# Moving the grid heads' values and output round trip from GpSimd's DMA queue to SyncE's

## The chip, the cores and the metric

The kernel runs on one core of a Trainium2 chip. The metric is the device time of one execution in microseconds (us), median of three runs. The core's engines work from separate instruction streams and meet at semaphores: TensorE (PE, with its weight loads as PEld) multiplies matrices, VectorE (DVE) and ScalarE (ACT) work on elements, GpSimd (POOL) and SyncE (SP) here do almost nothing but issue DMAs. Each DMA increments a semaphore when it has landed.

## The reference

A two-layer encoder on 1024 tokens of width 1024, in float32. Each layer has 16 heads of 64 in three kinds, then an output projection and a squared-ReLU MLP:

```python
for l in range(DEPTH):
    proj = rms_norm(x, g_mix[l]) @ w_in[l]
    o_a = dense_attention(qa, ka, kva[..., QK_NOPE:])          # 6 heads, low-rank q and kv, RoPE
    o_b = dilated_sliding_attention(rope(q), rope(k), v)       # 6 heads, three dilated bands
    o_c = neighbourhood_attention(qc, kc, vc, rpb[l])          # 4 heads on a 16 x 64 grid
    mixed = concat(rms_norm(o_a), rms_norm(o_b), rms_norm(o_c))
    x = x + mixed @ w_out[l]
    x = x + square(relu(rms_norm(x, g_mlp[l]) @ w_mlp_in[l])) @ w_mlp_out[l]
return rms_norm(x, g_final)
```

In the neighbourhood attention (the C or grid heads) the tokens form a grid of 16 rows by 64 columns; a query sees 8 x 16 positions around it, with a learned bias for each relative position.

## The kernel before

All matrix products keep float32 precision by splitting operands into a high and a low part. Per layer the stages are: projections of all heads, whose results go to DRAM (`feats` for queries and keys, `values` for values, each with both parts); attention; output projection; MLP. Attention is the stage that the change touches.

Attention runs the heads in the order A0 C0 A1 C1 A2 C2 A3 C3 A4 A5 B0 ... B5, numbered n = 0 to 15 (`HEADS`). Each head has 8 items of 128 queries. For an item TensorE computes scores into PSUM (`scores`, L1306, and L1297 for C), VectorE adds the bias and finds the maximum (L1052 for C), ScalarE takes the exponential (L799), TensorE transposes the probabilities (`turns`, L1320), ScalarE and VectorE split them into parts, and TensorE multiplies by the values (`weigh`, L1352, L1345 for C). Four items make a block; its product is finished by `merge` (L1362) and scaled by VectorE (L1083), into `O` for A and B and into `oC` for C. TensorE runs this as one written pipeline: transposes of an item stand two steps behind its scores, the product and the merge up to thirteen items behind. So the last output of head n is written while head n + 2 is already computing.

A head's inputs sit in one of two buffers, `head[n % 2]`: features in the first 4096 words, values behind them. The features of head n (six DMAs of 256 KB, for A four more RoPE quarters, L449) may be loaded when the scores of head n - 2 in that buffer are done; the values when the product of head n - 2 is done. For A and B the values are one DMA (L458). For C they are gathered in grid order by 16 DMAs of 64 KB (L587). A C head also has a bias table in two halves of 768 KB, `biasC[0]` for its first four items and `biasC[1]` for its last four (L427).

A C head's output is in grid order. It is brought into token order through DRAM: `park_grid` writes the eight tiles of `oC` to `grid_out` (L597), `read_grid` reads them back into `O` (L605).

Two queues issue these DMAs, each in its written order, and an issuing engine that waits for a semaphore holds everything behind it. SyncE's `load_head` issues features, both bias halves and A's and B's values. GpSimd issues C's values, waits for the output of the C head before, parks it, waits for the parks and reads back.

Of the kernel before, what the change touches and what calls it, by code (L numbers as in the profile page):

```python
# [5 lines left out]
P = 128  # L6
# [4 lines left out]
HD = 64  # L11
HA, HB, HC = 6, 6, 4
NH = HA + HB + HC
QL, KVL, RA = 256, 128, 32
GRID_W = 64
# [52 lines left out]
CKR, CKC = 12, 32  # L68
# [3 lines left out]
def c_cols(cb):  # L72
    return min(max(16 * cb - 8, 0), GRID_W - CKC)
# [7 lines left out]
HEADS = []  # L81
# [6 lines left out]
NB = NI // 4  # L88
# [101 lines left out]
ACCS = [e for e in EVENTS if e[0] == "acc"] + OUT_TILES  # L190
# [4 lines left out]
def job_end(job):  # L195

    return max(n for n, e in enumerate(ACCS) if JOB_OF.get(e[1], e[1]) == job) + 1
# [6 lines left out]
NTS = 3  # L204
# [14 lines left out]
def encoder(nc, x_in, wstream, gains, lat_gains, cos_in, sin_in, bias_b, bias_c, ident_in, pair_in, out):  # L219
# [69 lines left out]
    with ctx:  # L289
        ps = ctx.enter_context(nc.psum_tensor("ps", [P, 8, 512], f32))  # L290

        def sem(name):
            return ctx.enter_context(nc.semaphore(name))
# [21 lines left out]
        tab_in, kr_in = sem("tab_in"), sem("kr_in")  # L315
        head_in = [sem(f"head_in{k}") for k in range(2)]
        value_in = [sem(f"value_in{k}") for k in range(2)]
        grid_v_in, grid_parked, grid_back = sem("grid_v_in"), sem("grid_parked"), sem("grid_back")
        biasc_in = [sem(f"biasc_in{k}") for k in range(2)]
        s_done, mx_ready, p_ready = sem("s_done"), sem("mx_ready"), sem("p_ready")  # L320
        t_done, t_hi, t_lo = sem("t_done"), sem("t_hi"), sem("t_lo")
# [11 lines left out]
        def hold(eng):  # L333

            eng.sem_inc(passed, 1)
# [24 lines left out]
        def words(ap):  # L360

            return ap.bitcast(f32)
# [22 lines left out]
        def _(sp):  # L385
# [28 lines left out]
            def load_head(l, n):  # L414

                kind, h = HEADS[n]
                load_features(l, n)
                if kind == "C":
                    load_bias(l, 2 * (h - HA - HB))
                    load_bias(l, 2 * (h - HA - HB) + 1)  # L420
                else:
                    load_values(l, n)

            def load_bias(l, nc_half):
                if nc_half >= 2:
                    sp.wait_ge(mx_ready, l * NI + GRID_ITEM0[nc_half // 2 - 1] + 4 * (nc_half % 2) + 4)
                sp.dma_start(biasC[nc_half % 2][:, :, :], bias_c[l, nc_half // 2, nc_half % 2])\  # L427
                  .then_inc(biasc_in[nc_half % 2], 16)
# [23 lines left out]
            def load_values(l, n):  # L452
                kind, h = HEADS[n]
                k = n % 2
                hb = words(head[k][:, :])
                if n >= 2:
                    sp.wait_ge(pv_done, l * NB + 2 * (n - 1))
                sp.dma_start(hb[:, 4096:5120].rearrange("p (t d) -> p t d", d=P),  # L458
                             values[:, h * P:(h + 1) * P].rearrange("(t p) d -> p t d", p=P))\
                  .then_inc(value_in[k], 16)  # L460

            def stores_done(l):

# [108 lines left out]
        @block.gpsimd  # L572
        def _(pool):

            pool.memset(eps[:, :], EPS).then_inc(eps_set, 1)

            def load_grid_values(l, n):

                h, k = HEADS[n][1], n % 2
                if n >= 2:  # L580
                    pool.wait_ge(pv_done, l * NB + 2 * (n - 1))
                grid = values.rearrange("(r c) d -> r c d", c=GRID_W)
                for cb in range(4):
                    for rr in range(4):
                        dst = words(head[k][32 * rr:32 * rr + 32, 3072 + 512 * cb:3072 + 512 * (cb + 1)])
                        src = grid[rr:rr + 13:4, c_cols(cb):c_cols(cb) + CKC, h * P:(h + 1) * P]
                        pool.dma_start(dst.rearrange("c (g d) -> c g d", d=P),  # L587
                                       src.rearrange("g c d -> c g d")).then_inc(grid_v_in, 16)

            def park_grid(l, n):  # L590

                k = HEADS[n][1] - HA - HB
                pool.wait_ge(o_ready, l * NB + 2 * n + 2)
                rows = grid_out[k].rearrange("(f r c) d -> f r c d", f=2, c=GRID_W)
                for t in range(8):
                    cb, hf = t // 2, t % 2
                    pool.dma_start(rows[hf, :, 16 * cb:16 * cb + 16, :], oC[k % 2][:, t, :])\  # L597
                        .then_inc(grid_parked, 16)

            def read_grid(l, n):  # L600

                h = HEADS[n][1]
                k = h - HA - HB
                pool.wait_ge(grid_parked, (l * HC + k + 1) * 8 * 16)
                pool.dma_start(O[:, :, h * HD:(h + 1) * HD], grid_out[k].rearrange("(t p) d -> p t d", p=P))\  # L605
                    .then_inc(grid_back, 16)

            for l in range(DEPTH):
                for vt, e in enumerate(VSTAGED):
                    k = vt % 2  # L610
                    pool.wait_ge(acc_free_dve, l * DVE_FREE_N + frees_before(ACCS.index(e) + 1, False))
                    hold(pool)
                    h0, nh = {"uv": (0, HA), "bv": (HA, HB), "cv": (HA + HB, HC)}[e[1]]
                    pool.dma_start(values[e[2] * P:(e[2] + 1) * P, h0 * P:(h0 + nh) * P],
                                   words(vst[:, k, 0:nh, :].rearrange("p h d -> p (h d)"))).then_inc(vst_out[k], 16)
                pool.wait_ge(acc_done, l * len(ACCS) + job_end("cv"))
                hold(pool)
                for k in range(NTS):
                    pool.wait_ge(tst_out[k], (l + 1) * 16 * TST_N[k])
                    hold(pool)  # L620
                for k in range(2):
                    pool.wait_ge(vst_out[k], (l + 1) * 16 * (len(VSTAGED) // 2))
                    hold(pool)
                grids = [n for n in range(NH) if HEADS[n][0] == "C"]
                for n in grids:
                    load_grid_values(l, n)
                    if n > grids[0]:
                        park_grid(l, n - 2)
                        read_grid(l, n - 2)
                park_grid(l, grids[-1])  # L630
                read_grid(l, grids[-1])


        @block.scalar
        def _(act):
# [552 lines left out]
        def _(pe):  # L1188
# [50 lines left out]
            for l in range(DEPTH):  # L1239
# [84 lines left out]
                def weigh(b, part):  # L1324

                    kind, h, q = ITEMS[4 * b]
                    hb = head[(b // 2) % 2]
                    bank = ps[:, 6 + b % 2, :]
                    if part == 0:
                        pe.wait_ge(t_lo, l * NGR + ITEM_GROUPS[4 * b + 3][-1] + 1)  # L1330
                        n, k = b // 2, b // 2 % 2
                        if kind == "C":
                            pe.wait_ge(grid_v_in, (l * HC + h - HA - HB + 1) * 16 * 16)
                        else:
                            done = sum(kd != "C" for kd, _ in HEADS[k:n + 1:2])
                            pe.wait_ge(value_in[k], (l * VALUE_N[k] + done) * 16)
                        if b >= 2:
                            pe.wait_ge(o_ready, l * NB + b - 1)
                            pe.wait_ge(ot_ready, l * NB + b - 1)
                    if kind == "C":  # L1340
                        c, w = part // 2, part % 2
                        cb = q // 2 + c
                        for n, (g, a, z) in enumerate(((1, 0, 256), (2, 0, 256), (0, 0, 128), (3, 128, 256))):
                            v = hb[:, 3072 + (4 * cb + g) * P:3072 + (4 * cb + g + 1) * P]
                            last = pe.matmul(bank[:, c * 256 + a:c * 256 + z], v,  # L1345
                                             pT[:, b % 2, w, g, c * 256 + a:c * 256 + z],
                                             start=(w == 0 and n == 0), stop=(w == 1 and n == 3),
                                             skip_group_check=True)
                    else:
                        for kt in (2 * part, 2 * part + 1):  # L1350
                            for w in range(2):
                                last = pe.matmul(bank, hb[:, 4096 + kt * P:4096 + (kt + 1) * P],  # L1352
                                                 pT[:, b % 2, w, kt, :], start=(part == 0 and kt == 0 and w == 0),
                                                 stop=(part == 3 and kt == 7 and w == 1))
                    if part == 3:
                        last.then_inc(pv_done, 1)
# [95 lines left out]
TST_N = [sum(stores_of(e) for e in STORED[k::NTS]) for k in range(NTS)]  # L1452
TST_BEFORE = [stores_before(n % NTS, n) for n in range(len(STORED))]
HEAD_DMAS = {"A": 6 + 4, "B": 6, "C": 6}
HEAD_N = [sum(HEAD_DMAS[kd] for kd, _ in HEADS[k::2]) for k in range(2)]
VALUE_N = [sum(kd != "C" for kd, _ in HEADS[k::2]) for k in range(2)]
def turn_of(stg):

    e = STAGED[stg]
# [117 lines left out]
```

## Time and profile before

| | |
|---|---|
| median of 3 runs | 2938.32 us (2937.11 to 2938.68) |
| the profiled execution | 2937.11 us, span 2935.0 us |
| TensorE busy | 2854.4 us, 97% |
| VectorE busy | 1719.8 us, 59% |
| ScalarE busy | 1058.0 us, 36% |
| GpSimd busy | 141.7 us, 5% |
| mean granted clock of TensorE | 0.991 |
| DMA | 285.34 MB, mean 97 GB/s |
| GpSimd waiting for PE L1345 before L587 | 151.9 us in 6 waits |
| GpSimd waiting for VectorE before L597 | 68.8 us in 8 waits |

The span runs from the first to the last instruction; the execution's own time is 2.1 us longer. Engines overlap, so shares don't add up. Attention of layer 0 lies between about 287 and 640 us, that of layer 1 begins at about 1732 us; "landing" is the time from the start of a DMA's issue until its data are there.

### The profile page before, as it was taken

What the parts mean: (1) busy time and instruction counts of PE and PEld (TensorE: products, weight loads), DVE (VectorE), ACT (ScalarE), POOL (GpSimd) and SP (SyncE); (2) the same over time, 40 slices, a digit from 0 to 9 for tenths busy, and PEclk for the clock granted to TensorE, in tenths of its full rate; (3) what the DMA queues carried; (4) which work ended last, traced back from release to release, by engine and by line L of the source; (5) the groups of instructions that cost most, each with busy time, mean ns of one, the idle gap of its engine ahead of it and who ended that gap; (6) DMA issues with size and microseconds to landing.
All of it is one profiled execution on the core that took longest, in us unless ns stands there. A gap on an engine that the chain in (4) does not pass through costs nothing.

```text
span 2935.0 us, 39902 instructions
## 1 busy us (share of the span) xinstructions
PE 2854.4 (97%) x14640; PEld 2439.2 (83%) x14640; DVE 1719.8 (59%) x2998; ACT 1058.0 (36%) x1976; POOL 141.7 (5%) x253
## 2 busy tenths in 40 slices
PE   7999999989999999999999999999899999999998
PEld 7898888878888888888798978888788888888887
DVE  5641777875555455455666337788655455455457
ACT  5332777874311111111244237778632111111113
POOL 0000330000000000000000012300000000000000
PEclk9999999999999999999999999999999999999999
DMA  5656884313111111111146577743221111111111
GB/s 195 183 188 156 199 192 113 88 43 115 43 44 57 43 43 57 43 43 64 45 176 205 168 191 179 178 101 87 67 78 43 43 57 43 43 57 43 43 62 69
DMA packets 182359, 285.34 MB, mean 97 GB/s; under 512 B 48848, under 2 KB 138576, under 8 KB 172496
## 3 DMA queue, kind: packets, MB, share of 16 engines
q1 hardware_dynamic: 171600, 254.16, 29.7%
q0 software_dynamic: 10624, 29.41, 3.6%
q8 instruction: 81, 1.33, 0.2%
q14 instruction: 54, 0.44, 0.1%
HBM read 210.60 MB, written 72.88 MB: 97 GB/s over the span
## 4 chain that ended last, share of the span: by engine, by line
PE 86%; DVE 5%; issue 3%; DMA 3%; ACT 2%; DVEq 1%; SPq 0%; ACTq 0%; POOLq 0%
PE ps L1407 24%; PE ps L1233 20%; PE ps L1422 18%; PE ps L1306 7%; PE ps L1320 6%; PE ps L1352 6%; PE ps L1362 2%; PE ps L1201 1%; DMA biasC<-in_bias_c 1%; DMA values<-vst 1%; PE ps L1270 1%; PE ps L1345 1%; DVE x L1154 1%; DVE hn L908 1%; DVE vbuf L1141 1%
## 5 line engine op out<-in xcount | busy, mean ns | idle before, releaser
L1422 PE MATMUL ps<-w_dn,hid 128*128 128x512 f32 x3072 | 713.6, 391 | 1.4
L1407 PE MATMUL ps<-hT,w_up 128*128 128x512 f32 x3072 | 702.5, 389 | 3.3 <-DVE hT L891 3.3
L1422 PEld LDWEIGHTS ps<-w_dn,hid 128*128 128x128 f32 x3072 | 573.6, 188 | 132.5 <-DVE x L1154 14.0
L1407 PEld LDWEIGHTS ps<-hT,w_up 128*128 128x128 f32 x3072 | 576.2, 188 | 123.1 <-ACT rbuf L841 3.7
L1233 PE MATMUL ps<-ws,hT 128*128 128x384 f32 (+3 forms) x3072 | 607.7, 356 | 3.1 <-issue 1.6
L1233 PEld LDWEIGHTS ps<-ws,hT 128*128 128x128 f32 x3072 | 535.1, 190 | 50.3 <-DVE ws L891 2.7
L1154 DVE TENSOR_TENSOR x<-ps,x 128x512 f32<-128x512 f32 x512 | 342.9, 689 | 223.9 <-PE ps L1422 223.7
L1141 DVE TENSOR_TENSOR vbuf<-rbuf 128x512 f32<-128x512 f32 x128 | 88.6, 692 | 371.0 <-ACT rbuf L841 371.0
L792 ACT ACTIVATE pT<-ps 128x512 fp32r<-128x512 f32 (+1 forms) x448 | 240.5, 582 | 141.5 <-PE ps L1320 139.6
L891 DVE TENSOR_TENSOR pT<-ps,pT 128x512 fp32r<-128x512 f32 (+1 forms) x448 | 281.4, 664 | 6.9 <-ACT pT L792 5.8
L841 ACT ACTIVATE rbuf<-ps 128x512 f32<-128x512 f32 x128 | 76.6, 598 | 553.9 <-PE ps L1407 553.9
L799 ACT ACTIVATE prob<-ps,a_nm 128x1024 f32<-128x1024 f32 (+1 forms) x256 | 252.8, 987 | 35.5 <-DVE a_nm L1056 16.2
L827 ACT ACTIVATE w_dn<-raw 128x2048 fp32r<-128x2048 f32 x32 | 61.3, 1917 | 556.3 <-PE ps L1422 556.3
L1320 PE MATMUL ps<-ident,prob 128*128 128x128 f32 x1728 | 232.2, 273 | 5.9 <-DVE pT L891 3.0
L1306 PE MATMUL ps<-head 128*128 128x512 f32 x768 | 229.6, 400 | 7.1 <-DVEq L1002 5.2
L1320 PEld LDWEIGHTS ps<-ident,prob 128*128 128x128 f32 x1728 | 202.7, 140 | 39.2 <-ACT prob L799 8.3
L1352 PE MATMUL ps<-pT,head 128*128 128x512 f32 x768 | 225.2, 416 | 1.8 <-DVE pT L891 1.8
L1306 PEld LDWEIGHTS ps<-head 128*128 128x128 f32 x768 | 140.4, 190 | 37.1 <-DVEq L1002 6.1
L1352 PEld LDWEIGHTS ps<-pT,head 128*128 128x128 f32 x768 | 131.1, 190 | 20.8 <-DVE pT L891 4.0
L1039 DVE TENSOR_REDUCE a_nm<-ps 128x1 f32<-128x1024 f32 x96 | 117.4, 1223 | 51.1 <-PE ps L1306 48.9
L1044 DVE CUSTOM_DVE_ANT_0 ps<-ps,tabB 128x1024 f32<-128x1024 f32 x96 | 118.1, 1230 | 37.8 <-PE ps L1306 35.8
L1201 PE MATMUL ps<-ident,hn 128*128 128x128 f32 x448 | 70.3, 307 | 40.8 <-DVEq L910 20.5
(85 smaller groups left out, 2140.8 us busy)
## 6 DMA issues: line engine op xcount, KB each, us to landing
raw<-in_wstream SPq DMA_DIRECT2D x76, 1024.0 KB, 4.9
head<-feats SPq DMA_DIRECT2D x192, 256.0 KB, 6.3
feats<-tst SPq DMA_DIRECT2D x128, 192.0 KB, 2.6
values<-vst POOLq DMA_DIRECT2D x32, 384.0 KB, 3.2
head<-values SPq DMA_DIRECT2D x24, 512.0 KB, 4.0
biasC<-in_bias_c SPq DMA_DIRECT2D x16, 768.0 KB, 12.3
raw<-in_wstream SPq DMA_DIRECT2D x12, 768.0 KB, 5.8
x_park<-x SPq DMA_DIRECT2D x16, 512.0 KB, 9.5
```

What stands on the lines that cost most here:

```text
L792: act.activation(pT[:, b % 2, HI, k0:k0 + nk, (it % 4) * P:(it % 4 + 1) * P], ps[:, 4 + g % 2, 0:nk * P].rearrange("p (k s) -> p k s", s=P ...
L799: act.activation(probability(i), score(i), ACT.Exp, bias=a_nm[:, i:i + 1], scale=-1.0 if ITEMS[i][0] == "B" else 1.0, accum_out=a_den[:, i ...
L891: return dve.tensor_tensor(out_lo, full, words(hi), ALU.subtract)
L1044: dve.tensor_tensor_reduce(out=score(i), in0=score(i), in1=tabB[:, 896 - P * q:896 - P * q + SEQ], scale=1.0, scalar=-NEG, op0=ALU.add, op ...
L1141: dve.tensor_tensor(vbuf[:, k % 2, :], rbuf[:, k % 2, :], rbuf[:, k % 2, :], ALU.mult)
L1154: dve.tensor_tensor(x[:, s, cols], ps[:, 2 + m % 4, :], x[:, s, cols], ALU.add)\
L1233: last = pe.matmul(out_, a, b, start=(n == 0), stop=(n == len(mms) - 1))
L1306: last = pe.matmul(ps[:, b0 + kh, :], a, b, start=(k == 0), stop=(k == len(mm) - 1))
L1320: last = pe.transpose(ps[:, 4 + g % 2, j * P:(j + 1) * P], probability(i)[:, c:c + P], ident[:, :])
L1352: last = pe.matmul(bank, hb[:, 4096 + kt * P:4096 + (kt + 1) * P], pT[:, b % 2, w, kt, :], start=(part == 0 and kt == 0 and w == 0), stop= ...
L1407: last = pe.matmul(ps[:, k % 2, :], w_up[0 if first else 1][:, w1, kt, ft * P:(ft + 1) * P], hT[:, w2, kt, sh * 512:(sh + 1) * 512], start ...
L1422: last = pe.matmul(ps[:, 2 + m % 4, :], hid[slot][:, w1, ft, s * P:(s + 1) * P], w_dn[1 if last_group else 0][:, w2, ft, nh * 512:(nh + 1) ...
```

## The change

GpSimd keeps only the stores of the projection stage. Its three functions for the grid heads go to SyncE's queue: the gather of C's values becomes a branch of `load_values`, `park_grid` and `read_grid` are issued from within `load_head`. The C values now count on the semaphore of their buffer, as A's and B's do. GpSimd's waits for the stores at the end of the projections fall away; SyncE already had its own.

```diff
@@ load_head(l, n)
                 load_features(l, n)
+                if n >= 3 and HEADS[n - 3][0] == "C":
+                    read_grid(l, HEADS[n - 3][1] - HA - HB)
                 if kind == "C":
                     load_bias(l, 2 * (h - HA - HB))
+                load_values(l, n)
+                if n >= 2 and HEADS[n - 2][0] == "C":
+                    park_grid(l, n - 2)
+                if kind == "C":
                     load_bias(l, 2 * (h - HA - HB) + 1)
-                else:
-                    load_values(l, n)
+
+            def park_grid(l, n):
+                k = HEADS[n][1] - HA - HB
+                sp.wait_ge(o_ready, l * NB + 2 * n + 2)
+                rows = grid_out[k].rearrange("(f r c) d -> f r c d", f=2, c=GRID_W)
+                for t in range(8):
+                    cb, hf = t // 2, t % 2
+                    sp.dma_start(rows[hf, :, 16 * cb:16 * cb + 16, :], oC[k % 2][:, t, :]).then_inc(grid_parked, 16)
+
+            def read_grid(l, k):
+                h = HA + HB + k
+                sp.wait_ge(grid_parked, (l * HC + k + 1) * 8 * 16)
+                sp.dma_start(O[:, :, h * HD:(h + 1) * HD], grid_out[k].rearrange("(t p) d -> p t d", p=P))\
+                  .then_inc(grid_back, 16)
@@ load_values(l, n)
                 if n >= 2:
                     sp.wait_ge(pv_done, l * NB + 2 * (n - 1))
+                if kind != "C":
...
+                else:
+                    grid = values.rearrange("(r c) d -> r c d", c=GRID_W)
+                    for cb in range(4):
+                        for rr in range(4):
+                            dst = hb[32 * rr:32 * rr + 32, 3072 + 512 * cb:3072 + 512 * (cb + 1)]
+                            src = grid[rr:rr + 13:4, c_cols(cb):c_cols(cb) + CKC, h * P:(h + 1) * P]
+                            sp.dma_start(dst.rearrange("c (g d) -> c g d", d=P),
+                                         src.rearrange("g c d -> c g d")).then_inc(value_in[k], 16)
@@ gpsimd
-                for n in grids:
-                    load_grid_values(l, n)
-                    if n > grids[0]:
-                        park_grid(l, n - 2)
-                        read_grid(l, n - 2)
-                park_grid(l, grids[-1])
-                read_grid(l, grids[-1])
@@ weigh, on TensorE
-                        if kind == "C":
-                            pe.wait_ge(grid_v_in, (l * HC + h - HA - HB + 1) * 16 * 16)
-                        else:
-                            done = sum(kd != "C" for kd, _ in HEADS[k:n + 1:2])
-                            pe.wait_ge(value_in[k], (l * VALUE_N[k] + done) * 16)
+                        done = sum(VALUE_DMAS[kd] for kd, _ in HEADS[k:n + 1:2])
+                        pe.wait_ge(value_in[k], (l * VALUE_N[k] + done) * 16)
@@
+VALUE_DMAS = {"A": 1, "B": 1, "C": 16}
```

SyncE's queue at a grid head after C0, in the kernel before: six feature parts and both bias halves of the grid head, then the features of the A head behind it.

```order
L441 DMA head1_85<-feats 64x1024
L443 DMA head1_85<-feats 64x1024 x2
L441 DMA head1_85<-feats 64x1024
L443 DMA head1_85<-feats 64x1024 x2
L427 DMA biasC0_89<-in_bias_c 128x1536
L427 DMA biasC1_90<-in_bias_c 128x1536
L441 DMA head0_84<-feats 64x1024
L443 DMA head0_84<-feats 64x1024 x2
```

GpSimd's queue beside it, before: values of a grid head, the parks of the grid head before, the read back.

```order
L587 DMA head1_85<-values 32x4x128 x16
L597 DMA grid_out<-oC1_92 8x16x64 x8
L605 DMA O_83<-grid_out 128x8x64
L587 DMA head1_85<-values 32x4x128 x16
L597 DMA grid_out<-oC0_91 8x16x64 x8
```

SyncE's queue at the same place in the changed kernel (its line numbers are the changed kernel's):

```order
L461 DMA head1_85<-feats 64x1024
L463 DMA head1_85<-feats 64x1024 x2
L461 DMA head1_85<-feats 64x1024
L463 DMA head1_85<-feats 64x1024 x2
L447 DMA biasC0_89<-in_bias_c 128x1536
L488 DMA head1_85<-values 32x4x128 x16
L435 DMA grid_out<-oC0_91 8x16x64 x8
L447 DMA biasC1_90<-in_bias_c 128x1536
L461 DMA head0_84<-feats 64x1024
L463 DMA head0_84<-feats 64x1024 x2
```

The 16 values and 8 parks, with the waits ahead of them (for the product of the last head in this buffer, and for the last output of the grid head before), now stand between the two bias halves, and ahead of the next A head's features. At C0 the values stand there too, without parks and without a wait.

## Rows read from the trace of the kernel before

**Rows 1.** Busy time by engine, clock and DMA share while C2 runs.

```profile
core 0: us, PE busy (x) PEld busy (x) DVE busy (x) ACT busy (x) POOL busy (x), PEclk, DMA share, GB/s
390.00:407.00 17.00, 16.91 (x110) 14.66 (x108) 13.41 (x38) 12.47 (x30) 8.76 (x16) 1.00 0.88 193
```

**Rows 2.** GpSimd in order of time around C2 (start, duration, ..., idle before).

```profile
385.28 8.72 POOL L587 DMA_DIRECT2D head<-values  x16 [16.73 <-PE ps L1345]
395.91 4.75 POOL L597 DMA_DIRECT2D grid_out<-oC  x8 [1.91 <-DVE oC L1083]
```

**Rows 3.** VectorE in order of time: the last oC of C1, the fifth item of C2.

```profile
395.19 0.42 DVE L1083 TENSOR_TENSOR oC<-ps,a_rd 128x256 f32<-128x256 f32 x1
...
401.91 0.57 DVE L1052 CUSTOM_DVE_ANT_0 ps<-ps,biasC 128x384 f32<-128x384 f32 x1 [1.19 <-PE ps L1297]
```

**Rows 4.** TensorE in order of time: that item's transposes, A3's first scores.

```profile
404.76 0.49 PE L1320 MATMUL ps<-ident,prob 128*128 128x128 f32 x3
...
407.65 0.68 PE L1306 MATMUL ps<-head 128*128 128x512 f32 x2
```

**Rows 5.** Source line L449 (RoPE quarters) from 385 to 400 us: issues of A3.

```profile
L449 SPq DMA_DIRECT2D head<-feats x4: 421/422/593, 393.3 to 394.9; - x4
...
DMA to landing us min/median/max: 9.3/9.6/10.2
```

**Rows 6.** Source lines L449 (450 to 480 us), L521 and L545 (landing of tabB).

```profile
L449 SPq DMA_DIRECT2D head<-feats x4: 308/422/422, 463.0 to 464.2; - x4
...
DMA to landing us min/median/max: 2.5/2.7/2.9
...
L521 SPq DMA_DIRECT2D feats<-tst x64: 518/634/4433, 229.4 to 1732.7; - x64
...
DMA to landing us min/median/max: 5.3/5.6/5.9
```

**Rows 7.** SyncE in order of time: first and last issues for C1.

```profile
328.22 0.45 SPq L441 DMA_DIRECT2D head<-feats  x1
...
332.29 1.06 SPq L427 DMA_DIRECT2D biasC<-in_bias_c  x2
```

**Rows 8.** Source line L427 (bias halves) from 328 to 345 us.

```profile
DMA to landing us min/median/max: 8.9/9.5/10.1
```

**Rows 9.** SyncE in order of time: first feature part of the first B head.

```profile
467.57 0.45 SPq L441 DMA_DIRECT2D head<-feats  x1
```

**Rows 10.** Source line L443 (key features) from 466 to 480 us.

```profile
L443 SPq DMA_DIRECT2D head<-feats x4: 597/597/597, 468.1 to 470.6; - x4
...
DMA to landing us min/median/max: 4.3/5.4/6.5
```

**Rows 11.** VectorE and TensorE in order of time: C0's first item after its bias.

```profile
315.38 0.57 DVE L1052 CUSTOM_DVE_ANT_0 ps<-ps,biasC 128x384 f32<-128x384 f32 x1 [4.04 <-DMA biasC<-in_bias_c]
...
316.99 1.16 PE L1320 MATMUL ps<-ident,prob 128*128 128x128 f32 x8 [2.03 <-ACT prob L799]
```

**Rows 12.** TensorE in order of time at C0 of layer 1.

```profile
1762.34 1.26 PE L1320 MATMUL ps<-ident,prob 128*128 128x128 f32 x8 [3.03 <-DVE pT L891]
```

**Rows 13.** The stretch behind it, columns as in rows 1.

```profile
1762.00:1768.00 6.00, 5.66 (x25) 4.89 (x26) 4.14 (x11) 3.41 (x8) 0.00 (x0) 0.72 1.01 203
```

**Rows 14.** Waits from 1735 to 1780 us (total, times, longest).

```profile
PE ps L1320 <- DVE pT L891: 3.0, 1, 3.0
...
PE ps L1297 <- DMA head<-feats: 1.0, 1, 1.0
```

**Rows 15.** Source line L449 from 308 to 328 us: RoPE quarters of A1.

```profile
L449 SPq DMA_DIRECT2D head<-feats x4: 417/421/583, 313.1 to 314.6; - x4
...
DMA to landing us min/median/max: 12.1/12.2/12.5
```

**Rows 16.** TensorE in order of time: first scores of A1.

```profile
329.66 0.67 PE L1306 MATMUL ps<-head 128*128 128x512 f32 x2
```

**Rows 17.** GpSimd in order of time: parks of C3.

```profile
474.97 4.72 POOL L597 DMA_DIRECT2D grid_out<-oC  x8 [28.62 <-DVE oC L1083]
```

**Rows 18.** TensorE in order of time: first scores of the first B head.

```profile
497.29 1.08 PE L1306 MATMUL ps<-head 128*128 128x512 f32 x4
```

More of the change, by code:

```diff
@@ L317, in encoder @@
         value_in = [sem(f"value_in{k}") for k in range(2)]
-        grid_v_in, grid_parked, grid_back = sem("grid_v_in"), sem("grid_parked"), sem("grid_back")
+        grid_parked, grid_back = sem("grid_parked"), sem("grid_back")
         biasc_in = [sem(f"biasc_in{k}") for k in range(2)]
@@ L457, in load_values @@
                     sp.wait_ge(pv_done, l * NB + 2 * (n - 1))
-                sp.dma_start(hb[:, 4096:5120].rearrange("p (t d) -> p t d", d=P),
-                             values[:, h * P:(h + 1) * P].rearrange("(t p) d -> p t d", p=P))\
-                  .then_inc(value_in[k], 16)
+                if kind != "C":
+                    sp.dma_start(hb[:, 4096:5120].rearrange("p (t d) -> p t d", d=P),
+                                 values[:, h * P:(h + 1) * P].rearrange("(t p) d -> p t d", p=P))\
+                      .then_inc(value_in[k], 16)
+                else:
[6 more added lines that the diff above has]
+                                         src.rearrange("g c d -> c g d")).then_inc(value_in[k], 16)
             def stores_done(l):
@@ L575, in _ @@
             pool.memset(eps[:, :], EPS).then_inc(eps_set, 1)
[L577 to L606, printed above, removed]
             for l in range(DEPTH):
@@ L615, in _ @@
                                    words(vst[:, k, 0:nh, :].rearrange("p h d -> p (h d)"))).then_inc(vst_out[k], 16)
[L616 to L624, printed above, removed]
-                for n in grids:
-                    load_grid_values(l, n)
-                    if n > grids[0]:
-                        park_grid(l, n - 2)
-                        read_grid(l, n - 2)
-                park_grid(l, grids[-1])
-                read_grid(l, grids[-1])
         @block.scalar
@@ L1454 @@
 HEAD_DMAS = {"A": 6 + 4, "B": 6, "C": 6}
+VALUE_DMAS = {"A": 1, "B": 1, "C": 16}
 HEAD_N = [sum(HEAD_DMAS[kd] for kd, _ in HEADS[k::2]) for k in range(2)]
-VALUE_N = [sum(kd != "C" for kd, _ in HEADS[k::2]) for k in range(2)]
+VALUE_N = [sum(VALUE_DMAS[kd] for kd, _ in HEADS[k::2]) for k in range(2)]
 def turn_of(stg):
```

## The prediction

> **What bounds the kernel now.** I read the page's busy times first (they stand in the profile table above): TensorE computes in 97% of the span, GpSimd in 5%. A share is only an average, so I then cut the attention of layer 0 by heads. Where a grid head runs, TensorE is busy 16.91 of 17.00 us at full clock while the DMA engines are busy 0.88 of the time, at 193 GB/s [rows 1]. So TensorE bounds this stage, and the transfers have little slack. The page's list of waits has long ones on GpSimd, but these are waits of a queue that comes early; freeing GpSimd gives nothing. The question is only whether what SyncE issues still arrives in time. For that I read SyncE's, GpSimd's, VectorE's and TensorE's instructions in order of time around one grid head, then the times to landing by source line.
>
> I take heads A2 and C2 (n = 4, 5) and the next, A3 (n = 6), as the pattern. C1 and C3 stand 39 us to either side with the same spacing, and layer 1 repeats them.
>
> **Around one grid head now.** GpSimd issues the 16 value transfers of C2 at 385.28, when PV of C1 is done, and parks C1 from 395.91 on, when its last oC is written [rows 2]. VectorE writes that oC from 395.19 to 395.61, amid C2's own items, and takes up the first item of C2's second bias half at 401.91 [rows 3]. TensorE transposes that item at 404.76 and begins the scores of A3 at 407.65 [rows 4]. SyncE has issued both bias halves long before, and the last of A3's ten feature transfers at 394.9; that one has landed by 394.9 + 10.2 = 405.1, under 3 us before use [rows 5].
>
> **The change at C1, C2 and C3.** SyncE now does this in one row: C2's features and first bias half as before; a wait for PV of C1 (385.3), 16 value issues; a wait for oC of C1 (395.9), 8 parks; only then the second bias half; then A3's features. Behind the two waits stand the bias half, wanted at 401.9, and the features, wanted at 407.65.
>
> *Values.* SyncE's stores with short rows take 0.634 us in the median, its shortest RoPE issues 0.42 [rows 6]. 16 x 0.65 = 10.4 us ends at 395.7, before oC is ready: nothing at either price, with the wait for oC as cover.
>
> *Parks.* Not seen on SyncE. From below 8 x 0.42 = 3.4 us; from above 9, if one of the eight takes the 4.433 us that such a store once took [rows 6]. I take the median, 8 x 0.634 = 5.1: SyncE is free at 395.9 + 5.1 = 401.0.
>
> *Bias half.* C1's six feature parts and both halves (3.0 MB) were issued from 328.22 on, the last half at some 332.9, landing 10.1 us later at 343.0: 14.8 us in all [rows 7, 8]. Six parts without bias took from 467.57 to 470.6 + 6.5 = 477.1: 9.5 us [rows 9, 10]. So two halves add 5.3 us, one 2.65. A single large load by itself lands in 5.3 to 5.9 us [rows 6]; the half, issued at 401.0, near 406.6. From VectorE's start on a late item to TensorE's transposes of it C0 shows 316.99 - 315.38 = 1.6 us [rows 11]. Transposes then start at 408.3 instead of 404.76, 3.5 us late.
>
> *Features of A3.* The four RoPE quarters alone took from some 463.0 to 464.2 + 2.9 = 467.1, 4.1 us [rows 6]; about half of that is the fixed part that a transfer in a row of others does not pay again, so I add 2.2. 9.5 + 2.65 + 2.2 = 14.4 after 401.0: 415.4 against 407.65, 7.7 us late. Bias and features do not add up: after the bias TensorE works off the remaining items (407.65 - 404.76 = 2.9 us) to 411.2 and stands again until 415.4. The price is the larger delay, 7.7. From below: parks 3.4, RoPE hidden, 395.9 + 3.4 + 12.2 = 411.5, 3.9 us. From above: parks 9, 419.3, 11.6 us.
>
> *Clock.* [...] Here TensorE stands 3.5 and then 4.2 us. I add 1.7 (bounds 0 and 1.7).
>
> A head thus costs 9.4 us. TensorE is full in between, so nothing is made up; nor does the delay grow, since each release of SyncE hangs on TensorE's own progress and moves with it. 3 heads x 2 layers x 9.4 = 56.4 us.
>
> [...]
>
> **C0 and what comes late.** C0's values now go between its two bias halves, without a wait. In layer 1 TensorE stood 1.0 us for C0's features and 3.0 behind its first bias half, while GpSimd's values travelled beside them [rows 14]. Queued behind, they leave the way free: up to 4 us gained a layer. Against it, A1's features come after all of this; in layer 0 they landed by 314.6 + 12.5 = 327.1 for scores at 329.66 [rows 15, 16], so there the gain can be given back. I take -3 in layer 1 and 0 in layer 0, bounds -8 and +6 together.
> After C3 no bias waits. Its parks, from 474.97, push the first B head's features from 467.57 to 480; landed by 490, they are wanted at 497.29: hidden, with 7 us of cover [rows 9, 17, 18]. The read back into O waits on SyncE only after the next features are out, when the parks have landed, and nobody wants O for many heads: 0. The 104 issues that GpSimd loses in a layer were off the path: 0.
>
> **Sum.** 56.4 - 3 = 53.4 on the profiled execution's 2937.11 us (its span 2935.0 and 2.1 around it; the median of the runs is 1.2 higher): 2990.5.
>
> **Rivals.**
> *The features come sooner* (0.17). Short park issues, overlapping transfers, no lost clock: 6 x 3.9 - 3 = 20, so 2957. For it: RoPE alone landed in 2.9 us. Against it: no load of this size was quicker than rows 7 to 10.
> *One queue is slower than two* (0.16). Short rows ahead in SyncE's own queue hold back bias and features, or its issue is held up as it once was: 6 x (11.6 + 1.7) + 6 = 86, so 3023. For it: DMA busy 0.88. Against it: the queue is empty when the parks begin.
> *Not slower, as C0's gain decides* (0.04). If the second bias half lands before 403 and A3's features before 408.6, a head costs under 1 us, and C0's 8 us give 2935.1 or less to 2929.1, about 2932. It decides from 403 on: the earliest free SyncE is at 399.3, and the features would need 9.3 us where I count 14.4.
> *The change doesn't hold the bias up* (0.03). If oC were ready well before 395.9, values and parks would end before 401 and the bias would be in time: 2937. But oC's time is VectorE's row [rows 3], behind TensorE's merge, and nothing moves it forward.
> [...]
>
> **How the numbers follow.** Forecast 0.60 and the rivals as marked. The forecast's own range is 2968 to 3010; the bounds of the neighbours widen it to 2960 to 3014, which leaves out under 2 in 10. Under 0.2% (5.9 us) is no change that these runs can tell: faster 0.02, same 0.04, slower 0.94.
>
> **What would show it.** In the changed profile, three times a layer: SyncE's second bias half issued some 5 us after the last oC; VectorE's bias operation waiting 3 to 5 us for biasC; TensorE's first scores of A2, A3 and A4 standing some 4 us for the features; granted clock below 1 behind that; pairs of heads 48 us apart instead of 39. I am wrong if TensorE stands only once a pair (the features came sooner), if the B heads show a wait for features, or if the pairs keep their 39 us.

## The result and the profile after

| | before | changed |
|---|---|---|
| median | 2937.76 us (4 runs) | 3005.79 us (3001.18 to 3006.33, 4 runs) |
| ratio | | 1.0228, 95% interval 1.021 to 1.0246 |
| span of the profiled execution | 2935.0 us | 3010.9 us |
| mean granted clock | 0.991 | 0.976 |
| first scores of attention to first transposes after it, layer 0 | 655.41 - 287.52 = 367.9 us | 694.01 - 287.17 = 406.8 us |
| the same, layer 1 | 2102.06 - 1732.03 = 370.0 us | 2178.25 - 1774.57 = 403.7 us |

The change makes the kernel 2.3% slower. One execution of those reported below (7660 us, in the kernel with the parks alone on SyncE) stands far apart and is left out of its ratio. Of the 75.9 us that the span grew, the two attentions hold 38.9 + 33.7 = 72.6.

SyncE in order of time around C2 in the changed kernel; these lines answer to [rows 2, 5]:

```profile
399.59 7.47 SPq L488 DMA_DIRECT2D head<-values  x16
410.23 4.96 SPq L435 DMA_DIRECT2D grid_out<-oC  x8
415.24 0.46 SPq L447 DMA_DIRECT2D biasC<-in_bias_c  x1
415.74 0.50 SPq L461 DMA_DIRECT2D head<-feats  x1
...
420.49 2.19 SPq L469 DMA_DIRECT2D head<-feats  x4
...
428.52 3.28 SPq L461 DMA_DIRECT2D head<-feats  x1
```

The 16 values are out in 7.47 us, over 3 us before oC is ready: hidden. Then the parks take 4.96 us, and the second bias half starts at 415.24, 5.0 us after oC.

VectorE and TensorE in order of time behind it [rows 3, 4]:

```profile
423.45 0.57 DVE L1032 CUSTOM_DVE_ANT_0 ps<-ps,biasC 128x384 f32<-128x384 f32 x1 [8.14 <-DMA biasC<-in_bias_c]
```

```profile
418.98 0.52 PE L1277 MATMUL ps<-head 128*128 128x384 f32 x2
425.06 0.90 PE L1300 MATMUL ps<-ident,prob 128*128 128x128 f32 x3 [5.57 <-ACT prob L779]
426.63 1.11 PE L1322 MATMUL ps<-pT,head 128*128 128x256 f32 x4 [0.67 <-DVE pT L871]
...
432.29 1.22 PE L1286 MATMUL ps<-head 128*128 128x512 f32 x2 [0.70 <-DMA head<-feats]
```

VectorE stands 8.14 us for the bias half, TensorE then 5.57 us for the probabilities. What follows then takes 6.5 us, from 425.06 to 431.6, where it took 2.9 before, and A3's first scores wait only 0.70 us more for their features. That small wait still decides, by the landing of the four RoPE quarters at the end of A3's features:

```profile
L469 SPq DMA_DIRECT2D head<-feats x4: 313/419/586, 420.5 to 422.3; - x4
...
DMA to landing us min/median/max: 7.3/7.4/10.0
```

The last of them landed at 422.3 + 10.0 = 432.3 if it is the slowest of the four. Whatever the items before it cost, the scores could not start sooner.

The columns of [rows 1], in the changed kernel, show the clock while those items ran:

```profile
416.00:420.00 4.00, 3.50 (x20) 2.75 (x18) 0.00 (x0) 0.49 (x1) 0.00 (x0) 1.00 0.91 269
420.00:424.00 4.00, 0.00 (x0) 0.00 (x0) 0.55 (x2) 0.00 (x0) 0.00 (x0) 0.91 1.01 216
424.00:432.00 8.00, 5.85 (x24) 5.17 (x24) 4.93 (x18) 4.26 (x12) 0.00 (x0) 0.50 1.10 216
432.00:436.00 4.00, 3.71 (x11) 3.05 (x12) 0.74 (x1) 0.10 (x1) 0.00 (x0) 0.50 0.83 199
436.00:440.00 4.00, 4.00 (x22) 3.47 (x21) 3.17 (x6) 2.53 (x5) 0.00 (x0) 0.88 1.05 222
```

After the stand the granted clock reads 0.50 from 424 to 436. Before 432.3 this costs nothing of its own, since the features would have been waited for instead; behind 432.3 it does.

The list of waits over the whole execution:

```profile
DVE ps L1032 <- DMA biasC<-in_bias_c: 48.1, 10, 8.5
...
PE ps L1300 <- ACT prob L779: 27.5, 7, 5.9
...
PE ps L1286 <- DMA head<-feats: 11.8, 8, 2.7
```

A pair of heads now takes 450.81 - 399.59 = 51.2 us (the start of the values of C3 less that of C2) instead of 39.0: 12.2 us more. From oC to A3's first scores it is 432.29 - 410.23 = 22.1 us instead of 407.65 - 395.91 = 11.7: 10.3 us, and the rest of the pair is 1.9 us slower (18.5 instead of 16.6). That fits the clock, as the loss lies at the start of it: from A3's first scores to those of its third item it is 438.83 - 432.29 = 6.5 us instead of 412.00 - 407.65 = 4.4.

### The profile page after: what moved, and what is told of

It reads as the page before. It is cut to its first block, busy times and chain, and to the rows that moved or that the text cites. A ratio compares the mean times of both kernels' runs of the same rounds, so it can differ in the third digit from the quotient of the medians.

```text
span 3010.9 us, 39890 instructions
## 1 busy us (share of the span) xinstructions
PE 2890.4 (96%) x14640; PEld 2469.6 (82%) x14640; DVE 1720.6 (57%) x2998; ACT 1056.8 (35%) x1976; POOL 26.3 (1%) x53
## 4 chain that ended last, share of the span: by engine, by line
PE 81%; DVE 5%; DMA 5%; issue 3%; SPq 3%; ACT 2%; DVEq 1%; ACTq 0%; POOLq 0%
PE ps L1384 23%; PE ps L1213 20%; PE ps L1399 17%; PE ps L1286 7%; PE ps L1300 5%; PE ps L1329 4%; DMA head<-feats 3%; PE ps L1339 1%; PE ps L1181 1%; PE ps L1250 1%; DMA values<-vst 1%; SPq L463 1%; DVE x L1134 1%; SPq L488 1%; PE ps L1322 1%
## 5 line engine op out<-in xcount | busy, mean ns | idle before, releaser
L1300 PE MATMUL ps<-ident,prob 128*128 128x128 f32 x1728 | 239.0, 278 | 29.8 <-ACT prob L779 27.5
L1286 PE MATMUL ps<-head 128*128 128x512 f32 x768 | 239.4, 414 | 18.6 <-DMA head<-feats 11.8
```

Source lines behind the costliest of these rows:

```text
L1286: last = pe.matmul(ps[:, b0 + kh, :], a, b, start=(k == 0), stop=(k == len(mm) - 1))
L1300: last = pe.transpose(ps[:, 4 + g % 2, j * P:(j + 1) * P], probability(i)[:, c:c + P], ident[:, :])
```

## The experiments

The theory after the result: the values are harmless. The wait for oC holds SyncE; behind it stand 5 us of park issues, their transfers, the bias half and the features, and the features' landing sets the delay. The rivals: short-row values in SyncE's own queue; the late bias half alone; the parks' issue time; the parks' way through the DMA engines; or that one queue is worse than two.

### One part alone: values on SyncE, parks on GpSimd

```diff
-                if n >= 3 and HEADS[n - 3][0] == "C":
-                    read_grid(l, HEADS[n - 3][1] - HA - HB)
...
                 load_values(l, n)
-                if n >= 2 and HEADS[n - 2][0] == "C":
-                    park_grid(l, n - 2)
@@ gpsimd
+                for n in [n for n in range(NH) if HEADS[n][0] == "C"]:
+                    park_grid(l, n)
+                    read_grid(l, n)
```

> One part of the change alone: C's values go to SyncE's queue, between the two bias halves, while parks and read back stay on GpSimd. Theory (what costs is the wait for oC that stands ahead of the second bias half and the next features): SyncE is held by the wait for PV only, the bias half is issued some 9 us before its use and the features some 4 us later than before the change; 0 to 2 us a pair, so the time is 2935 to 2950, far below the changed kernel's 3006. Rival (values with short rows in SyncE's own queue slow everything queued there): at least half of the changed kernel's loss stays, 2970 or more.

Measured: 2943.01 us, ratio 1.0018 (1.0006 to 1.003). The first two pairs take 386.34 - 346.93 = 39.4 and 426.09 - 386.34 = 39.8 us, instead of 39.0. SyncE in order of time around C2 shows how close the cover is:

```profile
386.34 7.45 SPq L484 DMA_DIRECT2D head<-values  x16
393.83 0.43 SPq L443 DMA_DIRECT2D biasC<-in_bias_c  x1
394.31 0.45 SPq L457 DMA_DIRECT2D head<-feats  x1
```

The bias half is in time, the features start near 394 instead of 389.62 and A3's first scores wait 0.5 us. The largest waits for features are A1's, behind the values of C0: 2.6 us in layer 0 and 3.3 in layer 1. The values carry 5 of the 68 us, C0's share included.

### The other part alone: parks and read back on SyncE, values on GpSimd

```diff
                 if kind == "C":
                     load_bias(l, 2 * (h - HA - HB))
-                load_values(l, n)
+                else:
+                    load_values(l, n)
                 if n >= 2 and HEADS[n - 2][0] == "C":
                     park_grid(l, n - 2)
@@ gpsimd
+                for n in [n for n in range(NH) if HEADS[n][0] == "C"]:
+                    load_grid_values(l, n)
```

> The other part of the change alone: parks and read back go to SyncE, with the second bias half behind the parks as in the changed kernel; C's 16 values stay on GpSimd. Theory: nearly the whole loss is here, pairs of heads about 51 us apart, 2990 to 3010. Rival (values in SyncE's queue are part of it): 2950 to 2975.

Measured: 3003.13 us, ratio 1.0213 (1.0191 to 1.0234). The parks of the first three grid heads stand 408.66 - 357.07 = 51.6 and 457.76 - 408.66 = 49.1 us apart. Nearly the whole loss is here.

### The changed kernel with both bias halves ahead of the values

```diff
                 if kind == "C":
                     load_bias(l, 2 * (h - HA - HB))
+                    load_bias(l, 2 * (h - HA - HB) + 1)
                 load_values(l, n)
                 if n >= 2 and HEADS[n - 2][0] == "C":
                     park_grid(l, n - 2)
-                if kind == "C":
-                    load_bias(l, 2 * (h - HA - HB) + 1)
```

> The changed kernel with one move: the second bias half is issued right behind the first, ahead of values and parks; the next head's features still stand behind the parks. Theory (bias and features each have a wait, and the larger one counts): VectorE's wait for biasC goes, TensorE's first scores of A2, A3 and A4 now wait in one piece for features, 5 to 7 us, with a lower clock behind: 6 x 5 to 8 us, 2967 to 2985. Rival (the late bias half is nearly the whole loss, and the features come soon enough without it ahead of them): 2940 to 2955.

Measured: 2983.33 us, ratio 1.0154 (1.0137 to 1.0171). No wait for biasC is left in the list; the wait for features has taken its place:

```profile
PE ps L1285 <- DMA head<-feats: 38.2, 8, 6.5
```

```profile
422.04 1.22 PE L1285 MATMUL ps<-head 128*128 128x512 f32 x2 [5.76 <-DMA head<-feats]
```

The pair takes 440.93 - 393.48 = 47.5 us, 8.5 more than before the change. Taking the bias half out of the way gave back 3.8 us of 12.2, although VectorE had waited 8 us for it. So the two waits overlap, and the later one, for the features, sets the price. From oC to A3's scores it is 422.04 - 404.12 = 17.9 us instead of 22.1: what was gained is that the features no longer stand behind the bias half. From their first issue at 409.12 to A3's scores it is 12.9 us, where the prediction had reckoned 9.5 + 2.2 = 11.7.

### The wait alone

```diff
                 if n >= 2 and HEADS[n - 2][0] == "C":
-                    park_grid(l, n - 2)
+                    sp.wait_ge(o_ready, l * NB + 2 * (n - 2) + 2)
+                    hold(sp)
```

SyncE still waits for oC at this place, while parks and read back are issued by GpSimd.

> The changed kernel with the wait kept and the work behind it taken away: SyncE waits for oC at the same place, but parks and read back are issued by GpSimd. Theory (per pair: 5 us of park issue and some 2 us of park transfer ahead of bias and features; the rest is the wait's own place): a pair costs 12.2 - 5 - (0 to 2) = 5 to 7 us, 2970 to 2980. Rival (the wait alone is the price, the issues are cheap): 2995 or more. Rival (the wait's place alone costs nothing): 2945 or less.

Measured: 2972.74 us, ratio 1.0117 (1.0099 to 1.0135); a pair 438.13 - 393.63 = 44.5 us, 5.5 more than before the change. In its list of waits TensorE stands for features again:

```profile
PE ps L1309 <- DMA head<-feats: 27.1, 8, 3.9
```

About half of the loss is the place of the wait, with no park issued behind it. The other half is what the eight parks do in SyncE's queue: 6.7 us of a pair's 12.2. Of these, 5.0 are their issue. Another 1.2 are later landing: A3's scores start 420.16 - 404.34 = 15.8 us after the issue of the bias half, and 17.1 in the changed kernel. By source line the second bias half of C2 landed after

```profile
DMA to landing us min/median/max: 5.1/5.1/5.1
```

here, and in the changed kernel, with the parks ahead of it in the queue, after

```profile
DMA to landing us min/median/max: 8.0/8.0/8.0
```

### Parks that write a whole tile

```diff
-                rows = grid_out[k].rearrange("(f r c) d -> f r c d", f=2, c=GRID_W)
                 for t in range(8):
-                    cb, hf = t // 2, t % 2
-                    sp.dma_start(rows[hf, :, 16 * cb:16 * cb + 16, :], oC[k % 2][:, t, :]).then_inc(grid_parked, 16)
+                    sp.dma_start(grid_out[k, t * P:(t + 1) * P, :], oC[k % 2][:, t, :]).then_inc(grid_parked, 16)
```

> The changed kernel, but each of its 8 parks writes its tile of oC to DRAM as 128 rows in one block (both sides 128 x 64) instead of 8 x 16 rows; grid_out then holds the tiles in grid order, so this leaves out the reordering into token order. Same bytes, same waits, same place in the queue. [...]

I expected 2990 to 2996 if the parks' shape delays what is queued behind them, and 3000 to 3010 if it does not. The first was an estimate: the second bias half landing some 6 us after its issue instead of 8, features 15 instead of 17, pairs 49 us apart.

Measured: 2990.25 us, ratio 1.0174 (1.0156 to 1.0192). SyncE in order of time around C2:

```profile
404.64 3.67 SPq L433 DMA_DIRECT2D grid_out<-oC  x8
408.35 0.43 SPq L445 DMA_DIRECT2D biasC<-in_bias_c  x1
```

and by source line the landing of that bias half:

```profile
DMA to landing us min/median/max: 5.9/5.9/5.9
```

Same bytes, another shape: the bias half lands 5.9 instead of 8.0 us after its issue, and A3's scores start 423.80 - 408.35 = 15.5 us after it instead of 17.1. But the shape changes the issue as well, 3.67 us for the eight instead of 4.96. Of the 3.3 us that the pair gains (441.93 - 393.99 = 47.9 instead of 51.2), 1.3 are issue and 1.6 are the later features; what is left was not taken apart.

The queue's totals (packets, MB, share) differ little, first of the changed kernel and then of this one:

```profile
q1 hardware_dynamic: 207056, 266.76, 31.5%
```

```profile
q1 hardware_dynamic: 207568, 266.76, 31.6%
```

The bytes are the same and the packets are 512 more, 8 for each of the 64 parks. Why the transfers behind come later after parks of the first shape was not shown: the trace shows no single DMA engine, and the shape changes the issue time as well.

### Everything on SyncE, parks behind the next features

```diff
                 if kind == "C":
                     load_bias(l, 2 * (h - HA - HB))
+                    load_bias(l, 2 * (h - HA - HB) + 1)
+                if n >= 3 and HEADS[n - 3][0] == "C":
+                    park_grid(l, n - 3)
                 load_values(l, n)
-                if n >= 2 and HEADS[n - 2][0] == "C":
-                    park_grid(l, n - 2)
-                if kind == "C":
-                    load_bias(l, 2 * (h - HA - HB) + 1)
+                if n >= 3 and HEADS[n - 3][0] == "C":
+                    read_grid(l, HEADS[n - 3][1] - HA - HB)
```

> Everything on SyncE as in the changed kernel, but both bias halves ahead of the values, and the parks behind the next A head's features, ahead of that head's values. Theory: no transfer that anything needs soon stands behind the wait for oC; the loss goes: 2932 to 2945. Rival (moving 208 issues into one hardware queue costs in itself, by the queue's order or its issue time): 2955 or more.

Measured: 2932.89 us, ratio 0.9978 (0.9969 to 0.9988). The same DMAs on the same queue, in another order, and the loss is gone; the pair is back at 426.49 - 387.47 = 39.0 us. SyncE in order of time around C2:

```profile
387.47 7.45 SPq L487 DMA_DIRECT2D head<-values  x16
394.96 0.45 SPq L460 DMA_DIRECT2D head<-feats  x1
...
398.66 1.98 SPq L468 DMA_DIRECT2D head<-feats  x4
400.68 5.30 SPq L434 DMA_DIRECT2D grid_out<-oC  x8
```

The parks now start 2.6 us after oC is written (at 398.09 here), and no transfer that is wanted soon waits behind them. What is left is at C0: TensorE stood 2.9 us for A1's features in layer 0.

### The same with tabB loaded late

```diff
                     if n == 1:
                         stores_done(l)
+                    if n == 9:
                         sp.dma_start(tabB[:, :], bias_b).then_inc(tab_in, 16)
```

> The version with everything on SyncE and the parks behind the next features, and one more move: tabB (0.96 MB, used by B heads only) is loaded ahead of A5's features instead of ahead of C0's. Theory (the start of attention is bound by what the DMA engines can move, so A1's features come some 3 us earlier with tabB out of the way): TensorE's wait of 2.9 us for A1's features in layer 0 goes, 2 to 4 us less than without the move, 2926 to 2931. Rival (the features are late by the issue queue alone): within 1 us of it, 2932 to 2934.

Measured: 2929.60 us, ratio 0.9969 (0.9959 to 0.998). No wait of TensorE for features and none of VectorE for biasC is left. It beats both kernels, but the run does not say which of the two edits the gain belongs to.

### The kernel before with tabB loaded late

The same edit on the kernel before, with values, parks and read back on GpSimd.

> The kernel before, with one move: tabB is loaded ahead of A5's features instead of ahead of C0's; values, parks and read back stay on GpSimd. Theory (at the start of attention the DMA engines are full, and C0's values beside its features and bias are the other half of the load): VectorE's wait of 4 us for C0's first bias half and TensorE's waits for C0's features shrink by some 3 us a layer, 2931 to 2934, and the version with everything on SyncE, late parks and late tabB keeps 1 to 4 us of lead. Rival (the late tabB is the whole gain and the queue makes no difference): 2928 to 2930. Rival (values on GpSimd's queue block the way whatever tabB does): 2936 to 2938.

Measured: 2928.70 us, ratio 0.997 (0.9958 to 0.9982). My theory falls and the first rival holds: the late table is the whole gain. Busy times from 294 to 328 us, columns as in [rows 1], first of the kernel before:

```profile
294.00:328.00 34.00, 30.43 (x176) 25.32 (x176) 25.48 (x50) 23.74 (x51) 8.72 (x16) 0.98 0.91 216
```

and of this one:

```profile
294.00:328.00 34.00, 33.86 (x210) 28.83 (x209) 28.61 (x59) 26.16 (x56) 7.63 (x15) 1.00 0.98 230
```

TensorE is busy 3.4 us more in the same 34. This execution reached attention 3.0 us earlier, which the edit does not explain, so the lengths say it better: from the first scores to the first transposes behind attention it is 649.30 - 284.55 = 364.8 and 2091.76 - 1727.33 = 364.4 us, instead of 367.9 and 370.0. That is 8.7 of the 10 us. C0's features and bias were late because 0.96 MB that nobody wanted for some 200 us travelled ahead of them. With that out of the way these runs show no difference between the queues: 0.9969 and 0.997, within each other's intervals.

## Why the prediction was right, and where it was not

- *TensorE bounds, and freeing GpSimd gives nothing.* Right. The last two experiments show it: with nothing late, both queues give the same time within what the runs can tell.
- *Values hidden by the wait for oC.* Right, with more room than reckoned: 7.47 us against 10.4 taken. Alone on SyncE they cost 5 us over the whole kernel, where the sum had 0 for them and -3 for C0.
- *Parks 5.1 us.* Right: 4.96. There is some luck in it, as the price came from stores of another kind; the same bytes as whole tiles took 3.67.
- *Bias half.* Mis-sized. It landed 8.0 us after its issue, not 5.6, and the late item's transposes stood 5.57 us. The estimate came from loads with nothing ahead of them in their queue; here the parks were, and with parks of another shape it was 5.9, with none in its queue 5.1.
- *Features.* This is the term that sets the delay, and it was too small: 17.1 us from the bias half's issue to A3's scores where I had 14.4, so 10.3 us of delay instead of 7.7. About 1.6 of the missing 2.6 us goes with the parks' shape, 1.0 is the estimate's own: each transfer was reckoned from a row in which it ran under better conditions. The 2.2 us for the RoPE quarters in it were my estimate, half of their 4.1 alone, as a bias half in a row of others added 2.65 us where a large load by itself took 5.3 to 5.9; no run shows this term by itself. Together the features without a bias half ahead took 12.9 us to A3's scores, where the sum had 11.7.
- *The price is the larger delay, not the sum.* Right, shown by the kernel with both bias halves first: 8 us of VectorE's waiting removed gave back 3.8. But the split was wrong. I expected VectorE to wait 3 to 5 us and TensorE to stand 3.5 and then 4.2; VectorE waited 8.1, and TensorE stood 5.6 and then 0.7: at a granted clock of 0.50 the items in between took 6.5 us instead of 2.9 and filled the time. That comes close to the prediction's own sign of being wrong, a single stand in a pair, but not for the reason given there: the features came later than forecast, not sooner.
- *Clock.* 1.7 taken, 1.9 measured after the features. The 1.7 is 6 x 0.28, from the granted clock of 0.72 over the 6 us of [rows 13], behind the 3.03 us without work of [rows 12]. In the changed kernel the granted clock read 0.50 for 12 us, but most of that lay before the features had landed.
- *Six times a head's price.* 9.4 forecast; 12.4 and 12.2 in layer 0, 10.2 and 11.1 in layer 1.
- *C0: -3 in layer 1, 0 in layer 0.* Failed in layer 1. The bias half did come sooner (TensorE stood 0.9 instead of 2.0 us in layer 0, 1.4 instead of 3.0 in layer 1), and the waits of 1.5 and 1.0 us for C0's features are gone. But A1's features, now behind the values, gave it back: TensorE stood 2.6 us for them in layer 0 and 2.7 in layer 1. Up to the values of C1 layer 1 took 1836.13 - 1774.57 = 61.6 us, before 1793.05 - 1732.03 = 61.0.
- *B heads hidden.* Right: their features were issued at 518.36 and nothing waited.

The four pairs whose length the trace gives (51.4, 51.2, 49.2 and 50.1 us) cost 11.5 us each in the mean, so six heads 69 us where I had 56; C0 cost 2.2 us in layer 0 (61.0 instead of 58.8 from the first scores to C1's values) and 0.5 in layer 1, where I had -3. That is 72 of the 72.6 us in the profiled execution, which itself took 3012.7 us, 7 more than the median. The measured median, 3005.8 us, lies in the forecast's own range, but about as near to the rival *One queue is slower than two* (3023) as to the forecast (2990.5). That rival's mechanism came true in part: what stands behind the parks in SyncE's own queue lands later, the second bias half 8.0 us after its issue, and 5.1 with no park in that queue. This is the term that was short.

## What to carry to other kernels

A queue that issues early and waits long is not idle. On GpSimd's the waiting was free here, with TensorE busy 16.91 of 17.00 us beside it [rows 1]; the wait for oC alone, on SyncE's, cost 5.5 us a pair. Before moving a wait to another queue, list what stands behind it there and when each of those is wanted; the same 208 issues cost 68 us in one order and nothing in another. And where a stage opens with the DMA engines full, as here with a busy share of 0.91 from 294 to 328 us, look first for a transfer in that stretch that nobody wants yet; here one moved line gained 10 us, and the best order found on SyncE's queue 5.

## What the runs showed of the hardware

SyncE's issue is not of one price. It followed the shape. With the gap behind it, a value part (32 x 4 x 128) took 0.47 us, a park of 128 x 64 took 0.46, and one of the same bytes as 8 x 16 x 64 took 0.62. And it was longer where much was under way: in the changed kernel a single feature issue behind bias, features and values took 3.28 us at 428.52, where one at 415.74 took 0.50, and the 16 values of C0, issued behind some 3 MB, 11.88 us instead of 7.47. What holds the issue there was not tested.

Between the two queues the price differed, and not one way: the 16 issues of values took 7.47 us on SyncE and 8.72 on GpSimd, the 8 issues of parks 4.96 on SyncE and 4.75 on GpSimd.
